# The first head's values and gates projected inside the recurrence of a hybrid decoder layer

**Trace summary.** The page is one execution under the profiler, slowest core; times in us unless marked ns, Lnnn a source line. Parts: engine busy times, 40 slices in busy tenths (PEclk is TensorE's granted clock), DMA queues, the critical chain, the costliest instruction groups (busy, mean ns, idle before and its releaser), DMA issues.

```text
span 2370.8 us, 52310 instructions; the slowest of 8 cores (2361.8 to 2370.8 us)
## 1 busy us (share of the span) xinstructions
PE 2001.9 (84%) x16752; PEld 1148.2 (48%) x16914; DVE 1353.4 (57%) x3298; ACT 1567.3 (66%) x2117; POOL 151.8 (6%) x282
## 2 busy tenths in 40 slices
PE   2688989858889888888988988888898888889999
PEld 1333333326456446545645654554565456554444
DVE  2668878886556565555656556565555665443121
ACT  2777777744777777777777777777777777891000
POOL 1110000000000000100000010001000001000000
PEclk8899989979999999999999999999999999999999
DMA  6461211002000200200020020002000001333775
GB/s 135 174 87 32 43 30 34 23 23 19 4 8 6 24 6 8 24 6 8 6 24 8 6 26 6 6 8 22 8 9 6 6 6 23 64 99 113 233 236 186
DMA packets 102930, 106.57 MB, mean 45 GB/s; under 512 B 53731, under 2 KB 87948, under 8 KB 102668
## 3 DMA queue, kind: packets, MB, share of 16 engines
q1 hardware_dynamic: 45772, 69.13, 9.5%
q0 software_dynamic: 52288, 17.30, 7.2%
q10 hardware_dynamic: 4608, 16.78, 1.7%
HBM read 86.93 MB, written 33.57 MB: 51 GB/s over the span
## 4 chain that ended last, share of the span: by engine, by line
PE 53%; ACT 18%; issue 15%; DVE 9%; DMA 3%; another core or an unknown queue 1%; DVEq 1%; ACTq 1%; POOL 0%; SPq 0%; POOLq 0%
PE ps L559 14%; ACT pt L722 11%; PE ps L524 9%; PE ps L593 9%; PE ps L491 8%; PE ps L473 5%; ACT rq L687 2%; PE ps L418 2%; DVE uu L818 1%; PE ps L439 1%; PE ps L482 1%; DVE uu L810 1%; DMA xa<-x 1%; ACT a L671 1%
## 5 line engine op out<-in xcount | busy, mean ns | idle before, releaser
L722 ACT ACTIVATE pt<-ps 128x1024 bf16<-128x1024 f32 (+3 forms) x1152 | 1046.5, 954 | 249.3 <-PE ps L525 247.3
L559 PE MATMUL ps<-Vh,pt 128*128 128x129 bf16 x8448 | 590.3, 221 | 25.7 <-DVE pt L992 16.0
L559 PEld LDWEIGHTS ps<-Vh,pt 128*128 128x128 bf16 x8448 | 512.1, 98 | 147.0 <-issue 113.9
L524 PE MATMUL ps<-qT,kT 64*128 64x512 bf16 (+3 forms) x1152 | 373.6, 365 | 152.3 <-ACT pt L722 131.3
L525 PE MATMUL ps<-qT,kT 64*128 64x512 bf16 (+3 forms) x1152 | 378.1, 369 | 0.0
L491 PE MATMUL ps<-wvg,xT 128*128 128x256 bf16 x2048 | 304.7, 277 | 12.5 <-DVE gf L889 6.9
L473 PE MATMUL ps<-xT,wqk 128*128 128x512 bf16 x951 | 253.3, 385 | 10.9 <-ACT rq L682 4.3
L524 PEld LDWEIGHTS ps<-qT,kT 64*128 64x128 bf16 x1152 | 86.0, 93 | 342.0 <-issue 330.8
L992 DVE TENSOR_TENSOR pt<-pt,biasT 128x512 bf16<-128x512 bf16 (+1 forms) x312 | 178.6, 584 | 116.8 <-ACT pt L722 115.7
L491 PEld LDWEIGHTS ps<-wvg,xT 128*128 128x128 bf16 x2048 | 173.0, 99 | 106.0 <-issue 89.1
L593 PE MATMUL ps<-wo,mixc 128*128 128x512 bf16 x1003 | 220.1, 379 | 1.3 <-issue 0.3
(11 more groups left out here) (102 smaller groups left out, 2141.1 us busy)
## 6 DMA issues: line engine op xcount, KB each, us to landing
xa<-x SPq DMA_DIRECT2D x16, 1024.0 KB, 5.9
mixc<-mixscr SPq DMA_DIRECT2D x8, 2048.0 KB, 14.2
xres<-x SPq DMA_DIRECT2D x32, 512.0 KB, 7.8
out<-ores ACTq DMA_DIRECT2D x32, 512.0 KB, 5.8
mixscr<-ylb SPq DMA_DIRECT2D x64, 128.0 KB, 1.9
mixscr<-yat SPq DMA_DIRECT2D x64, 128.0 KB, 1.9
wl<-w_in POOLq DMA_DIRECT2D x16, 256.0 KB, 6.5
wqk<-w_in POOLq DMA_DIRECT2D x16, 256.0 KB, 8.2
```

The lines of the kernel that those rows point to most:

```text
L524: e.matmul(ps[:, b, c0:512], kT[h % 2][0:64, kb * 128:(kb + 1) * 128], qT[h % 2][0:64, qc * 512 + c0:(qc + 1) * 512], start=True, stop=True)
L559: r = e.matmul(ps[:, 4 + a // 3, o0:o0 + 129], pt[f % NPT][:, comp, j * 128:(j + 1) * 128], Vh[h % 2][:, kb, 0:129], start=(kb == 0 and a ...
L722: e.activation(out=pt[g % NPT][:, :, c0:512], in_=ps[:, b:b + 2, c0:512], func=AF.Exp).then_inc(sem["a_exp"], 1)
```

**Old kernel.**

- three runs: 2372.02, 2372.19, 2477.37 us
- profiled execution: 2372.36 us, span of its slowest core 2370.8 us
- busy over the span: PE 84%, DVE 57%, ACT 66%, POOL 6%
- one group of eight steps, 252.0 to 299.1 us: PE 39.94, DVE 38.93, ACT 37.12 us busy of 47.10, granted clock 0.96
- 252 to 257 us of it: PE 1.16, DVE 3.66, ACT 4.97 us busy of 5.00, granted clock 0.80
- 541.5 to 572.0 us (values and gates of head 0): PE 29.71, DVE 23.58, ACT 8.73 us busy of 30.50, granted clock 0.94

**Computes.**

```python
h = rms_norm(x, norm_gain)
z = jnp.einsum("bsd,de->bse", h, w_in)      # x_lru, g_lru, q, k, v, g_att
xc = causal_depthwise_conv(x_lru, conv_w, conv_b)
r  = sigmoid(xc @ w_r + b_r); ig = sigmoid(xc @ w_i + b_i)      # by block of 128 channels
log_a = -LRU_C * r * softplus(-lam)
a = exp(log_a); u = sqrt(-expm1(2 * log_a)) * (ig * xc)
y_lru = associative_scan(a, u) * silu(g_lru)
q, k = rms_norm(zq, q_gain), rms_norm(zk, k_gain)               # 8 heads, two components of 64
att = (softmax(q1 k1 / 8 + bias) - lam * softmax(q2 k2 / 8 + bias)) @ zv   # causal
y_att = rms_norm(att, subln_gain) * (1 - lam_init) * silu(g_att)
out = x + concat([y_lru, y_att]) @ w_out
```

**Modification.** Head 0's value and gate products leave their stage behind the query and key projection. `early(n)` gives step 10, 18, ..., 66 of the recurrence a pair of blocks: TensorE makes both between the step's gate product and its small gate products; the last pair comes behind its loop. VectorE evicts the first behind its scan and the second at the end of the step, and writes the two gates at the ends of the next two steps; ScalarE's two tanh come at the ends of steps n and n + 1. Three banks of PSUM (5 to 7) take the blocks in turn. The gate is multiplied in place, without the buffer g1, and gf has two buffers. Vh0, Gh0, wvg0, gf and th lie where xa and xs were, and the query and key weights lie on the recurrence's weights, so their loads, and those of wvg1, move to the end of the recurrence. The order inside the attention stays.

```diff
-NZF, NZQ, NRQ, NGF = 4, 3, 3, 3
+NZF, NZQ, NRQ, NGF = 4, 3, 3, 2
+def early(n):
+    return 2 * ((n - 10) // 8) if n >= 10 and n % 8 == 2 and n <= 66 else None
...
     def bank_vg(h, w):
-        return w % 6 if h == 0 else 7
+        return 5 + w % 3 if h == 0 else 7
...
# GpSimd
                 if c == 2:
                     e.wait_ge(sem["p_tr"], 32)
-                    head_weights(0)
-                    head_weights(1)
+                    vg_weights(0)
+            e.wait_ge(sem["p_x"], 56)
+            e.wait_ge(sem["p_g"], 56)
+            qk_weights(0)
             e.wait_ge(sem["v_ylb"], NU)
+            qk_weights(1)
+            vg_weights(1)
...
# TensorE
+            def vg_products(h, w, m0, m1):
+                b = bank_vg(h, w)
+                for m in range(m0, m1):
+                    i, k = divmod(m, 8)
+                    tb = 2 * w + i
+                    r = e.matmul(ps[:, b, i * 256:(i + 1) * 256], xT[:, k, tb * 128:(tb + 1) * 128], wvg[h % 2][:, k, :], start=(k == 0), stop=(k == 7))
+                if m1 == 16:
+                    r.then_inc(sem["p_vg"], 1)
+
+            def early_vg(w):
+                if w == 0:
+                    e.wait_ge(sem["d_wh0"], 32)
+                    e.wait_ge(sem["a_ev"], 16)
+                elif w == 1:
+                    e.wait_ge(sem["v_ev"], 16)
+                elif w >= 3:
+                    e.wait_ge(sem["v_gf"], w - 2)
+                vg_products(0, w, 0, 16)
...
+                if early(n) is not None:
+                    early_vg(early(n))
+                    early_vg(early(n) + 1)
                 if m >= 0:
...
+            early_vg(14)
+            early_vg(15)
...
-            for w in range(16):
-                unit_vg(0, w, 0, 16)
...
# ScalarE
+                if early(n) is not None:
+                    tanh_g(0, early(n))
+                elif early(n - 1) is not None:
+                    tanh_g(0, early(n - 1) + 1)
+            tanh_g(0, 15)
...
-            for w in range(16):
-                tanh_g(0, w)
...
# VectorE, behind the scan
+                if early(n) is not None:
+                    vg_evict(0, early(n))
...
# VectorE, at the end of the step
+                if early(n) is not None:
+                    vg_evict(0, early(n) + 1)
+                elif early(n - 1) is not None:
+                    gate_write(0, early(n - 1))
+                elif early(n - 2) is not None:
+                    gate_write(0, early(n - 2) + 1)
...
-            for w in range(18):
-                if w < 16:
-                    vg_evict(0, w)
-                if w >= 2:
-                    gate_write(0, w - 2)
```

More of the change, by code:

```diff
@@ L178, in build @@
     xlb = sb("xlb", [128, S + 8], BF16, at)
+    WL0 = at[0]
     wl = [sb("wl%d" % i, [128, 2, 8, 128], BF16, at) for i in range(2)]
@@ L188, in build @@
     gb = SGr[:, 9:11, :].rearrange("p a b -> p (a b)")
+    at = [XA0]
+    Vh = [sb("Vh0", [128, 32, 130], BF16, at)]
+    Gh = [sb("Gh0", [128, 32, 128], BF16, at)]
+    wvg = [sb("wvg0", [128, 8, 256], BF16, at)]
+    gf = [sb("gf%d" % i, [128, 2, 128], F32, at) for i in range(NGF)]
+    th = [sb("th%d" % i, [128, 2, 128], F32, at) for i in range(2)]
     at = [PH0]
@@ L193, in build @@
     kT = [sb("kT%d" % i, [128, S], BF16, at) for i in range(2)]
-    Vh = [sb("Vh%d" % i, [128, 32, 130], BF16, at) for i in range(2)]
-    Gh = [sb("Gh%d" % i, [128, 32, 128], BF16, at) for i in range(2)]
+    Vh += [sb("Vh1", [128, 32, 130], BF16, at)]
+    Gh += [sb("Gh1", [128, 32, 128], BF16, at)]
     pt = [sb("pt%d" % i, [128, 2, 512], BF16, at) for i in range(NPT)]
@@ L199, in build @@
     rq = [sb("rq%d" % i, [128, 512], F32, at) for i in range(NRQ)]
-    gf = [sb("gf%d" % i, [128, 2, 128], F32, at) for i in range(NGF)]
-    th = [sb("th%d" % i, [128, 2, 128], F32, at) for i in range(2)]
-    g1 = [sb("g1%d" % i, [128, 2, 128], F32, at) for i in range(2)]
     accs = [sb("accs%d" % i, [128, 8 * 129], F32, at) for i in range(2)]
@@ L209, in build @@
     mh4 = sb("mh4", [128, 4], F32, at)
-    assert at[0] >= XA0
+    assert at[0] <= WL0
+    at = [WL0]
     wqk = [sb("wqk%d" % i, [128, 2, 8, 128], BF16, at) for i in range(2)]
-    wvg = [sb("wvg%d" % i, [128, 8, 256], BF16, at) for i in range(2)]
+    wvg += [sb("wvg1", [128, 8, 256], BF16, at)]
+    assert at[0] <= XA0
     at = [SB0]
@@ L327, in _, with qk_weights @@
                 e.tensor_tensor(out=small[:, cs], in0=small[:, cs], in1=mhalf[:], op=ALU.pow).then_inc(sem["g_rs"], 1)
-            def head_weights(h):
+            def qk_weights(h):
                 for i, off in enumerate((OFF_Q, OFF_K)):
@@ L331, in head_weights, with vg_weights @@
                                 ).then_inc(sem["d_wh%d" % (h % 2)], 16)
+            def vg_weights(h):
                 for i, off in enumerate((OFF_V, OFF_AG)):
@@ L354, in _ @@
                     e.wait_ge(sem["p_z"], 16 * (h + 1))
-                    head_weights(h + 2)
+                    qk_weights(h + 2)
+                    vg_weights(h + 2)
                 if t == 56:
@@ L453, in _ @@
                     e.matmul(ps[:, 4, :], wig[:, m // 8, :], xcb[m % 2][:], start=True, stop=True).then_inc(sem["p_gt"], 1)
+            early_vg(14)
+            early_vg(15)
             e.wait_ge(sem["v_sgl"], NU)
             e.wait_ge(sem["a_ti"], NU)
-            freed = {0: ("a_xlb", NU), 1: ("v_sgl", NU), 2: ("a_xc", NU), 3: ("a_rr", NU), 4: ("a_ti", NU), 5: ("a_ev", 16), 6: ("v_ev", 16)}
+            freed = {0: ("a_xlb", NU), 1: ("v_sgl", NU), 2: ("a_xc", NU), 3: ("a_rr", NU), 4: ("a_ti", NU), 5: ("v_gf", 16), 6: ("v_gf", 14), 7: ("v_gf", 15)}
             def take(b, who, value):
@@ L484, in unit_vg @@
             def unit_vg(h, w, m0, m1):
-                b = bank_vg(h, w)
                 if m0 == 0:
[L487 to L493, removed]
+                    take(7, "v_gf", 16 * h + w + 1)
+                vg_products(h, w, m0, m1)
             def turn_y(t):
@@ L617, in xt_evict, with tanh_g @@
                              in_=ps[:, 5, :].bitcast(BF16).rearrange("p (a b) -> p a b", a=4), func=AF.Copy).then_inc(sem["a_ev"], 1)
+            def tanh_g(h, w):
+                m = 16 * h + w
+                e.wait_ge(sem["v_gf"], m + 1)
+                if m >= 2:
+                    e.wait_ge(sem["v_g1"], m - 1)
+                e.activation(out=th[m % 2][:], in_=gf[m % NGF][:], func=AF.Tanh, scale=0.5).then_inc(sem["a_th"], 1)
             squares(0)
@@ L687, in rsq @@
                 e.activation(out=rq[n % NRQ][:], in_=rq[n % NRQ][:], func=AF.Exp, scale=-0.5).then_inc(sem["a_rq"], 1)
[L689 to L694, removed]
             e.wait_ge(sem["v_set"], 9)
@@ L787, in diag, with vg_evict, gate_write @@
                                     ).then_inc(sem["v_dg"], 1)
+            def vg_evict(h, w):
+                m = 16 * h + w
+                src = ps[:, bank_vg(h, w), :].rearrange("p (a b) -> p a b", a=2)
+                e.wait_ge(sem["p_vg"], m + 1)
+                if w == 0 and h >= 2:
+                    e.wait_ge(sem["p_pv"], (h - 1) * NST)
+                e.tensor_copy(out=Vh[h % 2][:, 2 * w:2 * w + 2, 0:128], in_=src[:, :, 0:128]).then_inc(sem["v_vv"], 1)
+                if m >= NGF:
+                    e.wait_ge(sem["v_gg"], m - NGF + 1)
+                e.tensor_copy(out=gf[m % NGF][:], in_=src[:, :, 128:256]).then_inc(sem["v_gf"], 1)
+            def gate_write(h, w):
+                m = 16 * h + w
+                e.wait_ge(sem["a_th"], m + 1)
+                e.wait_ge(sem["v_gf"], m + 1)
+                e.scalar_tensor_tensor(out=gf[m % NGF][:], in0=th[m % 2][:], scalar=1.0, in1=gf[m % NGF][:], op0=ALU.add, op1=ALU.mult
+                                       ).then_inc(sem["v_g1"], 1)
+                e.wait_ge(sem["v_g1"], m + 1)
+                if w == 0 and h == 0:
+                    e.wait_ge(sem["v_sgb"], 1)
+                if w == 0 and h >= 2:
+                    e.wait_ge(sem["v_yb"], 32 * (h - 1))
+                e.tensor_tensor(out=Gh[h % 2][:, 2 * w:2 * w + 2, :], in0=gf[m % NGF][:], in1=sgb[:].unsqueeze(1).to_broadcast([128, 2, 128]), op=ALU.mult
+                                ).then_inc(sem["v_gg"], 1)
             diag(0)
@@ L819, in _ @@
                                              op0=ALU.mult, op1=ALU.add).then_inc(sem["v_hh"], 1)
+                if n == 9:
+                    e.wait_ge(sem["p_tr"], 32)
+                    e.memset(Vh[0][:, :, 128:130], 1.0).then_inc(sem["v_one"], 1)
+                if early(n) is not None:
+                    vg_evict(0, early(n))
                 if 0 <= m < NU:
@@ L850, in _ @@
             e.wait_ge(sem["d_ylb2"], 16 * 21)
-            for i in range(2):
-                e.memset(Vh[i][:, :, 128:130], 1.0).then_inc(sem["v_one"], 1)
+            e.memset(Vh[1][:, :, 128:130], 1.0).then_inc(sem["v_one"], 1)
             def z_evict(h, u):
@@ L878, in qk_write @@
```

(6 more changed lines are left out.)

**After the run.** The edit saved 0.82% of the run time.

The changed kernel takes 2353.67 us (median of five runs), the kernel before 2374.81 in the same five; the ratio of the two is 0.9918, with a 95% interval of 0.9899 to 0.9938: 0.8% faster, about 19 us by that ratio. The profiled execution took 2355.16 us, its slowest core 2353.6.

The account below looks back on a forecast made before the run. The prediction took TensorE's stage ahead of the scores as exposed, and VectorE and TensorE as both needing about 4.84 us a step in the recurrence. -28.9 + 10.5 + 3.5 = -14.9 us gave 2357 us, range 2346 to 2368.

Parts of the forecast that it names:

- The stage: Between last normalised key and first attention scores: without head 0's 256 value and gate products, scores start 28.9 us earlier.
- The gap: In the recurrence, TensorE idles 4.58 us per eight steps behind the square roots; two blocks' products, 3.8 us, fit there.
- The price per group: Recurrence, each group of eight steps: about 1.5 us longer through VectorE's new work, times seven, 10.5 us.
- VectorE term: Eight new operations, some 3.4 us a group; 0.7 us fill VectorE's wait for its first cast, leaving 2.7 us.
- the clock's return: With TensorE busy through the gap, the matmuls behind it speed up; about 1.15 us of VectorE's wait returns per group.
- The group that it had read: Recurrence stretch around 256.64 us, granted clock 0.80 around its slow matmuls, from which the 1.15 us wait was taken.
- slow products: Eight matmuls behind TensorE's gap take 2.79 us instead of 1.73; about 1.1 us should come back.
- The tail of scans: End of the recurrence: the last pair of blocks falls into VectorE's own scans and costs its full 3.5 us.
- The sum: Whole kernel: stage -28.9, groups +10.5, tail +3.5, together -14.9 us, so 2357 us.

**Why the range held and the sum was off.**

**The stage.** The prediction said that the 256 products of head 0's values and gates stand alone between the last key and the first scores, and that taking them away brings the scores forward by 28.9 us. From the recurrence's last output to the first scores it is 70.02 us before and 40.96 after, 29.06 less. With 256 products that nobody reads put back in that place the changed kernel went from 2353.67 to 2378.98 us. This is the main cause of the gain: 30 us of TensorE's work, with nothing else of the chain beside it, left the path, and what it cost elsewhere was 11 us.

**The gap.** It said that the products fit into TensorE's idle 4.58 us behind the square roots. They did: they take 3.66 us, and the wait left is 1.10. The place decides it: with each pair one step earlier, ahead of the products on which the roots wait, a group of eight steps took 52.0 us instead of 46.8, and the kernel 2398.37.

**The price per group; this step was mis-sized.** The prediction put a group at 1.5 us more, 10.5 for seven; it came to 0.34, and to 2.4 us for all seven. Its VectorE term was about right: 2.7 us foreseen, 2.37 measured (ScalarE's two tanh included), as the difference between 46.75 us (the change) and 44.38 (only the gap filled, with products that compute nothing, and VectorE as before). With five of eight of VectorE's new operations issued twice a group took 1.42 us more still, so most of their time does lie on the chain. What failed was the size of the clock's return. The prediction took 1.15 us, from one group; filling the gap alone gave 2.03 per group. The group that it had read, 45.5 us at a granted clock of 0.96, was one of the mild ones: others of the same core stood at 47.0 to 47.2 with 0.93, and the mean over groups and cores was 46.41. In that one group the change cost 47.13 - 45.50 = 1.6 us, close to the forecast of 1.5: filling the gap alone took it to 44.20, so the clock gave 1.3 there and the new work cost 2.9. Over all groups the change cost 0.34. Its reading of the slow products was loose as well: it set 2.79 us, their length in the timeline, against 1.73, their share of the chain; in the timeline the same eight take 1.89 at full clock, so they were 0.9 us too long, and not 1.1. The chain of the kernel before shows the spread, with the read group in the middle (start us, length us):

```profile
209.64 3.41 PE ps L418 x8
256.85 2.59 PE ps L418 x8
302.31 3.41 PE ps L418 x8
```

The two others belong to groups of 47.2 and 47.0 us. The slow matmuls show in the timeline of the kernel before, where the weight loads behind the gap start 0.43 us apart, against 0.216 in the eight matmuls of 1.73 us:

```profile
256.22 0.15 PEld L418 LDWEIGHTS ps<-xT,wl 128*128 128x128 bf16 x1 [0.28 <-issue]
...
256.65 0.15 PEld L418 LDWEIGHTS ps<-xT,wl 128*128 128x128 bf16 x1 [0.28 <-issue]
...
257.07 0.15 PEld L418 LDWEIGHTS ps<-xT,wl 128*128 128x128 bf16 x1 [0.28 <-issue]
```

That is the lower of the clock's two levels, 1.2 GHz, behind 4.58 us of idling; with the gap filled the clock stays at the upper one, 2.4 GHz. The Trainium skill ("TensorE: Matmul & The Clock Gate", Part 1) says that an idle array is put to half its clock, with 426.7 ns from start to start for 512 columns there and 215.7 at full clock; this trace agrees, with 0.43 and 0.216 us.

**The tail of scans.** 3.5 us were foreseen for the last pair, 3.05 came. With five operations issued again it grew by another 1.67, so each is paid in full there.

**The attention; the prediction had nothing for it.** It takes 1802.6 us from first scores to end instead of 1797.8, with the same order of operations. Two things make up the 4.84 us between ScalarE's first and last eviction of accumulators. First, each of the first seven heads has one stretch between two of ScalarE's evictions that lasts 33.3 or about 34.9 us (up to 36.1 in the first head), by whether TensorE's clock falls in it, and after the change it falls more often: over seven heads and eight cores 35 of 56 such stretches are the long kind before, 38 with only the gap filled, 47 after, and 41 to 48 in the three variants of the changed kernel. Why is open. The one ahead of the seventh head's fifth eviction on core 2, in the kernel before:

```profile
1903.10:1936.40 33.30, 28.11 (x314) 19.42 (x315) 17.10 (x53) 25.86 (x35) 2.21 (x5) 1.00 0.03 10
```

and after the change:

```profile
1878.80:1913.90 35.10, 30.00 (x315) 20.02 (x315) 17.20 (x53) 25.96 (x35) 2.20 (x5) 0.95 0.03 9
```

These chunks, with three more in the last head, sum to 2.7 us of the 4.84. The other 2.1 are steps of 0.25 to 0.65 us in eight chunks (one of them shorter), the same on all eight cores. They don't hang on the missing stage: with it put back they stayed. Nor on TensorE's stream: with 224 matmuls more in the kernel before nothing of them appeared. They hang on the place that an instruction has in its engine's count. Number VectorE's entries in a trace in order of time, waits included, and cut them into blocks of 128: in the attention of all six traces and eight cores, each of the 400 operations that start 0.37 to 0.45 us behind the end of a wait's entry, and not some 0.05 as is usual, is the 60th of its block. With the change VectorE has 7509 entries instead of 7505 and ScalarE 6101 instead of 6102 (its gate work waits for other semaphores), so other operations stand in that place, and where nothing hides the delay a chunk grows by about 0.35 us, or 0.27 where it is ScalarE's. The chunk that went from 16.38 to 17.02 us shows it at the eviction of the values, on core 2 before and after:

```profile
920.09 0.42 DVE L886 CAST Vh<-ps 128x256 bf16<-128x256 f32 x1 [0.42 <-PE ps L491]
894.80 0.42 DVE L837 CAST Vh<-ps 128x256 bf16<-128x256 f32 x1 [0.77 <-PE ps L430]
```

The other 0.28 us of that chunk come from a wait of ScalarE, the 60th of a block in its own count. With 40 more instructions in VectorE's stream VectorE's delays moved and ScalarE's stayed: that chunk became 16.67 us, one of 26.17 went back to 25.82 as before the change, and another went from 48.68 to 49.03. What the engines do at that entry isn't shown.

At the attention's entry the change loses 1.3 us by the low clock (50.92 us to ScalarE's first eviction, and 49.60 with the products put back and the clock at 1.00). It gains about as much, since a table load of ScalarE is gone: the kernel before, which takes 51.00 us there at a clock of 1.00, loads a table behind the gates' tanh, on all cores 9.0 us behind the first scores. After the change, and with the products put back, no load stands there.

```profile
581.75 1.28 ACT L682 ACT_TABLE_LOAD   x1 [0.61 <-remote]
```

**The sum.** -14.9 us were forecast (stage -28.9, groups +10.5, tail +3.5). Measured on the means of the cores: -29.06, +2.4, +3.05, +4.8 for the attention and +0.7 at the start (which differs from core to core by 5.7 us before and 4.7 after, and is not told apart from chance): -18.1. The sum came within 4 us by luck, since 8 us too many for the groups and 5 too few for the attention stood against each other; either alone would still have lain in the range of 2346 to 2368.

**What to carry to other kernels.**

Work taken from a stage that one engine has alone is worth its full time; put it where that engine waits for another, and behind, not ahead of, the product on which the other waits: here that place was worth 5.3 us in a group of 46.8, of which some 1.6 came with a table load of ScalarE that moved along. The gap of 4.6 us in TensorE's work cost another 2.03 us a group, since the matmuls behind it ran at the lower clock; read such a price over all repetitions of the gap and not over one, since it varied between groups of one trace. What the moved work still cost was set by the engine that evicts it, here 2.4 us a group, nearly all on VectorE, which was told apart by filling the gap with products that nobody reads.

**What the runs showed of the hardware.**

Matmuls whose result nobody reads, put into a gap of 4.6 us that came seven times, took a kernel of 2373.54 us to 2359.41 (ratio 0.9926). The length of a group with the gap open varied from 45.5 to 47.5 us between groups and cores with the same instructions, and with the gap filled by no more than 0.03 us from core to core (44.2 to 44.6 between groups). VectorE's 60th entry of every 128, counted from the start of the trace, started some 0.35 us late wherever nothing hid it, the same on all eight cores; with 40 of its instructions more ahead of the attention the delays fell on other operations, and chunks of the attention changed by 0.35 us.
